# A decoder layer on eight cores: first modulation tile issued by ScalarE, tables loaded behind four weight tiles

### What is the reference?

```python
cs = jax.nn.silu(c)
mod = (cs @ w_ada[l] + b_ada[l]).reshape(B, 6, 1, D_MODEL)      # w_ada: 2048 x 12288
shift1, scale1, gate1 = mod[:, 0], mod[:, 1], mod[:, 2]
shift2, scale2, gate2 = mod[:, 3], mod[:, 4], mod[:, 5]
h = rmsnorm(x, g_pre_mix[l]) * (1.0 + scale1) + shift1
proj = h @ w_in[l]                                             # 2048 x 4416
...
o = jnp.concatenate([rmsnorm(o_mla, g_out_mla[l]), rmsnorm(o_moba, g_out_moba[l])], axis=-1)
x = x + gate1 * rmsnorm(o @ w_out[l], g_post_mix[l])
h2 = rmsnorm(x, g_pre_ffn[l]) * (1.0 + scale2) + shift2
y2 = peer(h2, w_peer_q[l], sub_keys_1[l], sub_keys_2[l], u_experts[l], v_experts[l])
x = x + gate2 * rmsnorm(y2, g_post_ffn[l])
```

### Which lines change?

ScalarE issues `w_ada` tile 0 on its own queue as its first instruction, with a semaphore of its own (`ada_first`); GpSimd starts with tile 1, and the semaphore of ring slot 0 counts one turn fewer. SyncE loads `cst` and `turn` after the first four weight tiles (`WRING` is 4) instead of ahead of them.

```diff
+def ada_turn(n):
+
+    return n // RING + (1 if n % RING or n == 0 else 0)
...
-        hb_ld = sem("hb_ld")
+        hb_ld, ada_first = sem("hb_ld"), sem("ada_first")
...
             sp.dma_start(flat(hT[:, :, :]), args["x_all"]).then_inc(ld_x, 16)
-            sp.dma_start(cst[:, 0:C_LOADED], args["cst"]).then_inc(ld_cst, 16)
-            sp.dma_start(turn[:, :, 1, :], args["turn"]).then_inc(ld_turn, 16)
             for m, (name, i, width) in enumerate(TILES):
+                if m == WRING:
+                    sp.dma_start(cst[:, 0:C_LOADED], args["cst"]).then_inc(ld_cst, 16)
+                    sp.dma_start(turn[:, :, 1, :], args["turn"]).then_inc(ld_turn, 16)
                 if m >= WRING:
                     sp.wait_ge(w_used, m - WRING + 1)
...
-            for n in range(ADA_TILES + G2_RING):
+            for n in range(1, ADA_TILES + G2_RING):
                 if n >= RING:
                     pool.wait_ge(ada_used, ada_done(n - RING))
...
-                        pe.wait_ge(ada_full[n % RING], 16 * (n // RING + 1))
+                        pe.wait_ge(ada_full[n % RING], 16 * ada_turn(n))
...
+            act.dma_start(ring[:, 0, :], args["w_ada"][0]).then_inc(ada_first, 16)
             act.wait_ge(ld_vec, 16)
...
-                    dve.wait_ge(ada_full[n % RING], 16 * (n // RING + 1))
+                    dve.wait_ge(ada_full[n % RING] if n else ada_first, 16 * ada_turn(n))
```

### What does the profiler show before the change?

One profiled execution on the slowest core, in us unless ns is written; L12 is line 12 of the kernel. 1 busy time (PEld: TensorE's weight loads), 2 busy tenths in 40 slices (PEclk: granted clock), 3 DMA queues, 4 the chain that ended last, 5 costly groups with the idle time before them and its releaser, 6 DMA issues.

```text
span 740.7 us, 6016 instructions; the slowest of 8 cores (734.8 to 740.7 us)
## 1 busy us (share of the span) xinstructions
PE 485.8 (66%) x2429; PEld 219.3 (30%) x2429; DVE 346.9 (47%) x546; ACT 87.3 (12%) x196; POOL 61.3 (8%) x84
## 2 busy tenths in 40 slices
PE   0519549987976576657547675556675856667776
PEld 0417437765622222212114311101132322122201
DVE  0774467456643350942613650201994732534445
ACT  1201010101200000001202100101020121122212
POOL 1000000000000000000000000000021221212210
PEclk9958859987997676677657798757785787898856
DMA  8999999999999999999999999999999999999992
GB/s 234 341 338 328 342 338 333 338 330 341 339 338 339 324 344 339 333 332 342 334 336 346 333 331 330 339 348 333 346 335 341 334 341 332 345 341 339 335 317 90
DMA packets 20633, 242.94 MB, mean 328 GB/s; under 512 B 3760, under 2 KB 4528, under 8 KB 4656
## 3 DMA queue, kind: packets, MB, share of 16 engines
q0 software_dynamic: 11520, 144.89, 56.9%
q1 hardware_dynamic: 8496, 97.22, 40.0%
q10 hardware_dynamic: 590, 0.45, 0.2%
HBM read 260.59 MB, written 0.26 MB: 352 GB/s over the span
## 4 chain that ended last, share of the span: by engine, by line
DMA 74%; PE 16%; DVE 7%; issue 1%; ACT 1%; DVEq 0%; POOLq 0%
DMA ring<-w_ada 20%; DMA wring<-w_p 17%; DMA rows<-experts,idx 10%; DMA wring<-w_gate 7%; DMA wring<-w_pq 6%; DMA wring<-w_out 6%; DMA wring<-w_uk 5%; DMA rows<-experts,idx_m 4%; PE ps L491 3%; DVE rows L1323 2%; DVE acc L1033 2%; PE ps L478 2%; PE ps L652 2%; PE ps L845 1%; PE ps L473 1%
## 5 line engine op out<-in xcount | busy, mean ns | idle before, releaser
L1033 DVE SCALAR_TENSOR_TENSOR acc<-ring,small,acc 128x1024 f32<-128x1024 f32 (+1 forms) x105 | 182.8, 1741 | 98.2 <-DMA ring<-w_ada 95.2
L491 PE MATMUL ps<-wring,hT 128*128 128x512 f32 x128 | 82.8, 807 | 47.3 <-DMA wring<-w_p 46.6
L1323 DVE SCALAR_TENSOR_TENSOR rows<-rows,ps 128x1024 f32<-128x1024 f32 x64 | 75.5, 1218 | 52.2 <-DMA rows<-experts,idx 40.0
L768 PE MATMUL ps<-hbw,sel 96*128 96x512 bf16 x128 | 49.3, 488 | 29.5 <-DVE rows L1323 28.4
L491 PEld LDWEIGHTS ps<-wring,hT 128*128 128x128 f32 x128 | 31.1, 255 | 98.6 <-DMA wring<-w_p 59.4
L478 PE MATMUL ps<-hT,wring 128*128 128x256 f32 x256 | 59.7, 386 | 0.0
L478 PEld LDWEIGHTS ps<-hT,wring 128*128 128x128 f32 x256 | 47.4, 190 | 12.3 <-issue 6.5
L399 POOL DMA_DIRECT2D ring<-w_ada x40 | 21.3, 535 | 348.5 <-DVE acc L1033 347.7
L403 POOL DMA_INDIRECT rows<-experts,idx x30 | 30.4, 1013 | 228.3 <-DVE idx L1239 132.2
L473 PE MATMUL ps<-hT,wring 128*128 128x256 f32 x128 | 35.9, 430 | 14.4 <-ACT hT L879 14.4
L845 PE MATMUL ps<-rows,mixw 128*32 128x512 f32 x256 | 44.5, 795 | 0.6 <-ACT mixw L988 0.6
(11 more groups left out here) (293 smaller groups left out, 417.8 us busy)
## 6 DMA issues: line engine op xcount, KB each, us to landing
ring<-w_ada POOLq DMA_DIRECT2D x40, 2048.0 KB, 33.5
wring<-w_p SPq DMA_DIRECT2D x16, 1408.0 KB, 34.9
wring<-w_out SPq DMA_DIRECT2D x8, 2048.0 KB, 29.8
wring<-w_pq SPq DMA_DIRECT2D x8, 2048.0 KB, 22.7
wring<-w_gate SPq DMA_DIRECT2D x7, 2048.0 KB, 20.5
wring<-w_p SPq DMA_DIRECT2D x8, 1600.0 KB, 33.0
wring<-w_uq SPq DMA_DIRECT2D x3, 1536.0 KB, 36.4
hT<-x_all SPq DMA_DIRECT2D x1, 2048.0 KB, 15.7
```

Of the source, the lines that this page charges most:

```text
L491: mm(ps[:, n, :], hT[:, k, t * P:(t + 1) * P], w_tile(m)[:, c * 512:(c + 1) * 512], start=k == 0, stop=k == KD - 1)
L768: last = mm(ps[:, 1 + 2 * hf + n, :], sel[:, t, :], hbw[:, c0:c0 + CB], start=True, stop=True)
L1033: ins = stt(a, src, cs[:, k:k + 1], a, ALU.mult, ALU.add)
L1323: stt(half, half, 1.0, flat(ps[:, 1 + 2 * hf:3 + 2 * hf, :]), ALU.mult, ALU.mult, accum_out=dots[:, i, hf:hf + 1]).then_inc(u_dot, 1)
```

### How long did it take before?

| | |
|---|---|
| median of 3 executions | 736.13 us (735.72 to 737.74) |
| profiled execution | 742.54 us, span of its slowest core 740.7 us |
| spans of the eight cores | 734.8 to 740.7 us |
| busy, share of the span | PE 66%, PEld 30%, DVE 47%, ACT 12%, POOL 8% |
| moved by DMA | 242.94 MB a core, mean 328 GB/s |
| chain that ended last | DMA 74%, PE 16%, DVE 7%, issue 1%, ACT 1% |

### Did it help?

Change in run time: +1.4%.

Beside the kernel before at 735.92 us, the changed kernel took 747.99 us (744.12 to 750.59), both medians of four runs; they stand 12.1 us apart. The ratio, estimated from the runs of both and not the quotient of the two medians, is 1.014, 95% interval 1.0104 to 1.0177: 10.3 us slower, with an interval of 7.7 to 13.0 us.

A forecast was written before the change was run, and what follows sets the result against it. The prediction took the chip's transfers to bound the kernel nearly everywhere. From 736.1 us it took 0.8 for the earlier start and added 7 of idle transfers and 1 of thin restart: 743.3 us, range 738.5 to 748.5.

The forecast's parts named there:

- The transfers are the bound, and missed bytes are paid at the end: Nearly the whole kernel: DMA share 1.00 at 337 GB/s from 83 to 720 us, so bytes not moved early cost time later.
- Small tables behind four weight tiles hold back the sum: Start of TensorE: transposes wait for the table load, so the first modulation sum starts near 78 us instead of 53.
- The tables land at 76 to 78 us, since the queue moves the same bytes ahead of them: SyncE's first in, first out queue: tables, now behind four weight tiles, land near 76 to 78 us.
- the forecast's own chain: From tables at 77 us through transposes, copy, sum, additions, tile 4, issue and packet start: 12.3 us, reaching 89 us.
- The tables make the stall, ScalarE's issue only gains: Start of the kernel: late tables leave transfers idle 7 us plus 1 us thin restart; earlier issues are credited 0.8 us.
- The requested 26 MB run dry near 82 us: Before tile 8's request: x, tables, four weight and eight modulation tiles, about 26 MB, are all moved near 82 us.
- 8 us of idle and thin transfers: After transfers run dry near 82 us: 7 us idle until 89 us, plus 1 us for a thin restart.
- 0.8 us from the earlier start: Kernel start: ScalarE issues the first modulation tile at 0.75 instead of 1.27 us, weight tiles about 1 us earlier; gain 0.8 us.
- The total: Whole kernel: 743.3 us, range 738.5 to 748.5; chances faster 0.03, same 0.07, slower 0.90.

### Why was the prediction right, and where it was not?

The main cause: the changed kernel is slower, 1.014 times the time of before or 10.3 us by that ratio (medians 747.99 and 735.92 us; 1.0129 in a second comparison, 740.36 against 731.05), because its transfers stand still around 84 us. It is bound by them nearly everywhere, and the missing transfer time, 9.6 us averaged over the cores between 76 and 96 us, is paid at the end. The hole comes from a chain of waits. The tables land near 78 us. TensorE works in order, cannot do four transposes and so not the first modulation sum. VectorE waits for that sum ahead of tile 4. GpSimd cannot request tile 8, which goes into the slot that tile 4 leaves, until 88.77 us, and all that was requested had landed between 81 and 83 us. That the stop of the transfers and not TensorE's lateness is what costs was shown directly: when VectorE took tiles 4 and 5 before its wait, the transposes still ran at 79.60 us, the transfers went on, and the time was 1.0017 times that of the kernel before, interval 0.9996 to 1.0039, in the comparison where the whole change was at 1.0129.

Point by point:

- *The transfers are the bound, and missed bytes are paid at the end.* Right. They ran at a DMA share of 1.00 and 337 GB/s from 83 to 720 us before. In the second comparison the hole was worth 9.3 us of transfer time, and the kernel took 9.3 us more than the one before and 8.5 us more than the one in which VectorE worked ahead. In the first pair of traces 9.6 us were missing in the hole, 1.0 was gained at the start and 2.5 behind the hole, and the cores' spans grew by 6.1 us on average.
- *Small tables behind four weight tiles hold back the sum.* Right: with only the identity (64 KB) loaded early, TensorE waiting for the rest near the end of the first projection, and all else of the change kept, the first sum ran at 53.96 us and the ratio was 0.9985 (0.9962 to 1.0008).
- *The tables land at 76 to 78 us, since the queue moves the same bytes ahead of them.* This step failed, and its number (77.9 measured) came out by luck: two errors of 5 to 7 us each cancelled. The forecast took the landing of the last weight tile before, 75.7 us, which had x, tables and turns ahead of it, as that of the tables, as if they were the last to land. But the turns stand behind them: with the tables and turns moved alone, the last weight tile landed at 63.1 us, the tables at 70.6 and the turns at 77.6, and TensorE waits for the tables only. The forecast then left out what ScalarE's issue costs: a third queue takes its share of the same transfer engines, and SyncE's transfers wait. x, 2 MB, landed 23.7 us after its issue in place of 15.7, and the tables seven us later than with them moved alone. From tables at 70.6 us, the forecast's own chain would have requested tile 8 at 80.4 us, before the transfers ran dry at 82.
- *The tables make the stall, ScalarE's issue only gains.* Wrong by the same step. The tables and turns moved alone gave 1.0029 (0.9994 to 1.0064), the ScalarE issue alone 1.0017 (0.9987 to 1.0047), and the pair 1.013 to 1.014. Neither part costs much; together they bring the request over the edge.
- *The requested 26 MB run dry near 82 us.* Right: on the slowest core 182 GB/s from 80 to 84 us and none from 84 to 88. It is a threshold: with tables and turns behind three weight tiles the sum was 17.8 us late in place of 26.9, tile 8 was requested at 79.62 us, and the ratio was 1.0021 (0.9991 to 1.0052).
- *8 us of idle and thin transfers.* Too small; it was 9.6. From the tables' landing to the request of tile 8 the forecast's terms are 9.8 us (transposes, copy, sum, additions, tile 4), which puts the request at 86.8; it was at 88.77. One us is the tables at 77.9 and not 77, half a us the transposes, which took 1.09 us and not 0.6, and the rest the steps from engine to engine, which the sum left out. In the first 4 us of full share after it only 197 GB/s moved on the slowest core.
- *0.8 us from the earlier start.* Good: 1.0 us, in the first 20 us, where the mean over the cores rose from 259.0 to 275.2 GB/s. It is ScalarE's issue that gives it: with that alone the mean was 268.6, with the tables alone 258.9.
- *The total.* The range of 738.5 to 748.5 held 747.99, but near its upper end; the forecast was 743.3. The kernel is slower, as was given a chance of 0.90, by less than 2%. That the total held owes something to the two errors that cancelled.

The Trainium skill, DMA: Bandwidth & Descriptors, section "Issuing engines are not separate DMA queues", states that transfers started by ScalarE, SyncE or GpSimd all run on the same 16 DMA engines and interleave. This case's traces agree: x took 23.7 us with three queues at work and 15.7 with two. The same page of the Trainium skill, section "Queues, rings and completion order", adds that each DMA engine takes turns between the queues that have work, a packet at a time; the later landing of x fits that, though no run here measured the turns themselves.

What stays open: by the slowest core the 0.29% of the tables moved alone is not told from zero. Averaged over the eight cores, its span was 2.6 us longer than that of the kernel before, with a standard error of 0.5 us, and its trace moved 323 GB/s from 76 to 96 us where the kernel before moved 337, which is worth 0.9 us; the rest is not accounted for. VectorE working ahead was not tried in the kernel before, so that it gains something by itself is not excluded, though outside the hole its trace and that of the whole change moved the same.

### What carries over to other kernels?

In a kernel bound by transfers, ask of every small early load who waits for it in order, and follow that chain to the next request of a large transfer; what counts is whether the request comes before the bytes already requested have landed. Compare the two times with a sum of bytes: here 26 MB at 314 GB/s gave 83 us, requests at 79.6 and 81.4 us cost at most 0.6%, and one at 88.8 us cost 1.3 to 1.4%. Count for a load only what stands ahead of it in its queue, and know whose landing the engine waits for: the turns, 128 KB, landed 7 us behind the tables. A first tile moved to a queue of its own makes the other queues' loads late, so count it when the margin is a few us.

### What did the hardware show that was not expected?

- A third active queue pushed the small first load back too: `vec`, 45 KB and issued first on SyncE's queue, landed 6.5 us after its issue with ScalarE's queue at work and 2.5 us without. Tile 0 itself gained 1 us (17.8 us from issue to landing against 18.8), while x lost 8. The same was seen on all eight cores: `vec` took 1.9 to 2.8 us without and 6.3 to 8.5 with ScalarE's queue at work.
- Small loads held up the large ones behind them in one queue. Before, x landed at 16.9 us, the tables (300 KB) at 23.3, the turns (128 KB) at 30.4, and the last of four weight tiles at 75.7; with tables and turns behind them that tile landed at 63.1, although 128 KB are 0.4 us at 337 GB/s. The engines were not idle meanwhile: from 24 to 30 us their share was 1.00 at 329 GB/s.
- TensorE's granted clock was 0.50 of full speed, the 1.2 GHz level, from 76 to 88 us in the changed kernel, after 39.5 us without work. The four transposes of the changed kernel took 1.09 us there, 0.60 in the kernel before at a granted clock of 1.00, where they followed the sum of squares without a pause.
